# A layout of the gate matrix in DRAM that is contiguous by key, with a second staging buffer and four spill slots

**Profiler page.** How to read it: one execution, slowest core, us unless ns; L and a number is a source line. 1 busy time by engine, 2 the same in 40 slices (tenths; PEclk the granted TensorE clock), 3 DMA queues, 4 the chain that set the end, 5 groups by cost and what they waited for, 6 DMA issues and landing times.

```text
span 3008.4 us, 40272 instructions
## 1 busy us (share of the span) xinstructions
PE 2899.1 (96%) x13614; PEld 2437.7 (81%) x13614; DVE 1793.9 (60%) x2944; ACT 812.8 (27%) x1351; POOL 2170.7 (72%) x1223
## 2 busy tenths in 40 slices
PE   7999999999999999999999989999999998999997
PEld 6788877788887888888888889899998865778885
DVE  5578756221133888888890067676777667776611
ACT  3245223221011212121121133233232456232201
POOL 6843564577787698989987777878786551678876
PEclk9999999999999999999999999999999998999999
DMA  4211221233333345555545499999997320223331
GB/s 144 91 57 49 91 84 56 63 92 97 126 105 97 111 132 190 184 192 182 182 138 200 160 342 316 302 307 302 305 307 254 92 73 15 70 88 95 97 98 63
DMA packets 237070, 447.68 MB, mean 149 GB/s; under 512 B 120992, under 2 KB 137504, under 8 KB 235936
## 3 DMA queue, kind: packets, MB, share of 16 engines
q1 hardware_dynamic: 191792, 314.90, 33.4%
q0 software_dynamic: 24576, 67.20, 6.5%
q10 hardware_dynamic: 20592, 64.23, 5.5%
HBM read 385.44 MB, written 60.82 MB: 148 GB/s over the span
## 4 chain that ended last, share of the span: by engine, by line
PE 74%; POOL 14%; DVE 5%; issue 4%; DMA 1%; ACT 1%; POOLq 0%; DVEq 0%; ACTq 0%; SPq 0%
PE bank L680 18%; PE bank L682 17%; PE bank L681 17%; POOL v_rows L597 8%; POOL row_acts L605 5%; PE banks L680 2%; PE banks L682 2%; PE banks L681 2%; PE banks L831 2%; PE banks L980 2%; PE banks L793 1%; PE banks L795 1%; PE banks L794 1%; PE banks L896 1%; DMA v_rows<-weights,v_row_of_choice 1%
## 5 line engine op out<-in xcount | busy, mean ns | idle before, releaser
L547 POOL TENSOR_TENSOR w_hi<-w_raw,ones 128x1024 fp32r<-128x1024 f32 x364 | 696.9, 1915 | 656.0 <-PE bank L682 438.1
L549 POOL TENSOR_TENSOR w_lo<-w_raw,w_hi 128x1024 fp32r<-128x1024 f32 x364 | 893.8, 2455 | 28.6
L680 PE MATMUL bank<-h_hi,w_hi 128*128 128x512 f32 x2000 | 792.1, 396 | 8.1 <-DVE h_lo L1992 7.1
L682 PE MATMUL bank<-h_hi,w_lo 128*128 128x512 f32 x2000 | 779.5, 390 | 0.0
L681 PE MATMUL bank<-h_lo,w_hi 128*128 128x512 f32 x2000 | 778.5, 389 | 0.0
L680 PEld LDWEIGHTS bank<-h_hi,w_hi 128*128 128x128 f32 x2000 | 376.0, 188 | 92.5 <-DVE h_lo L1992 13.9
L682 PEld LDWEIGHTS bank<-h_hi,w_lo 128*128 128x128 f32 x2000 | 375.3, 188 | 80.2
L681 PEld LDWEIGHTS bank<-h_lo,w_hi 128*128 128x128 f32 x2000 | 376.0, 188 | 75.3 <-issue 2.2
L597 POOL DMA_INDIRECT v_rows<-weights,v_row_of_choice x256 | 297.2, 1161 | 78.0 <-issue 75.9
L1642 ACT ACTIVATE act_out_stage<-bank 128x512 f32<-128x512 f32 x128 | 76.6, 598 | 578.5 <-PE bank L682 501.9
L2537 DVE SCALAR_TENSOR_TENSOR token_sums<-v_rows,row_weights,token_sums 128x1024 f32<-128x1024 f32 x127 | 164.0, 1292 | 102.3 <-DMA v_rows<-weights,v_row_of_choice 96.9
(11 more groups left out here) (488 smaller groups left out, 5601.6 us busy)
## 6 DMA issues: line engine op xcount, KB each, us to landing
w_raw<-weights SPq DMA_DIRECT2D x430, 512.0 KB, 3.7
acts<-act_out_stage ACTq DMA_DIRECT2D x128, 256.0 KB, 2.9
v_raw<-weights SPq DMA_DIRECT2D x64, 512.0 KB, 5.2
gates<-gate_stage ACTq DMA_DIRECT2D x6, 4096.0 KB, 12.8
acts_in<-acts SPq DMA_DIRECT2D x128, 192.0 KB, 5.0
gates_in<-gates SPq DMA_DIRECT2D x128, 192.0 KB, 5.5
v_rows<-weights,v_row_of_choice POOLq DMA_INDIRECT x256, 4.4
resid<-x SPq DMA_DIRECT2D x4, 512.0 KB, 7.8
```

What stands on the lines that cost most here:

```text
L547: nc.gpsimd.tensor_tensor(w_hi[:, pair, :], w_raw[:, slot, :], one_col.to_broadcast((P, 1024)), ALU.mult).then_inc(hi_split, 1)
L549: nc.gpsimd.tensor_tensor(w_lo[:, pair, :], w_raw[:, slot, :], f32(w_hi[:, pair, :]), ALU.subtract).then_inc(split_done, 1)
L680: mm(out_, hi, rhs_hi, start=first, stop=False)
L682: return mm(out_, lo, rhs_hi, start=False, stop=last)
```

**Old kernel.**

| | before |
|---|---|
| median of 3 (lowest to highest) | 3009.84 us (3003.88 to 3011.19) |
| the profiled execution: its time / its span | 3010.22 us / 3008.4 us |
| PE busy, share of the span | 96% |
| POOL / DVE / ACT busy | 72% / 60% / 27% |
| DMA packets: all / under 512 B | 237,070 / 120,992 |
| chain that ended last: PE / POOL / DVE / issue | 74% / 14% / 5% / 4% |

**Reference program.**

```python
def peer_ffn(h, w_q, sub_keys, expert_u, expert_v):
    ...
    top_s, top_i = lax.top_k(s, PEER_TOPK)
    cand = top_s[:, :, 0, :, None] + top_s[:, :, 1, None, :]
    ...
    best_s, best_c = lax.top_k(cand.reshape(T, PEER_HEADS, PEER_TOPK * PEER_TOPK), PEER_TOPK)
    expert_idx = jnp.take_along_axis(
        cand_idx.reshape(T, PEER_HEADS, PEER_TOPK * PEER_TOPK), best_c, axis=-1)
    gates = jax.nn.softmax(best_s, axis=-1)
    ...
        u = jnp.take(expert_u, ib, axis=0)
        act = jax.nn.gelu(jnp.einsum('td,thkd->thk', xb, u).astype(jnp.float32))
        w = (gb * act).astype(xb.dtype)
        v = jnp.take(expert_v, ib, axis=0)
        return jnp.einsum('thk,thkd->td', w, v)
```

**Patch.** The gate matrix in DRAM is laid out by key, then row, then token. A store of a lot now writes runs of 64 tokens (256 B) and a read of one key takes runs of 384 tokens (1.5 KB); before, a store wrote 32 KB in one piece for each partition, and a read took six runs of 256 B for each. A second staging buffer is used by lots 2 and 4, each buffer has its own semaphore, and the activation spills go through four slots. Several semaphores are merged, and the sum over rows (`summed`) lies at another place.

```diff
+ACT_SLOTS = 4
+STAGE_OF_LOT = (0, 0, 1, 0, 1, 0)
...
-    act_out_s = place("act_out_stage", [P, 2, T], A0)
+    act_out_s = place("act_out_stage", [P, ACT_SLOTS, T], A0)
...
-    stage = place("gate_stage", [P, NKEYS, STAGED_TOKENS], A0 + 64 * KB)
+    stages = [place(f"gate_stage{n}", [P, NKEYS, STAGED_TOKENS], A0 + at * KB) for n, at in enumerate((64, 8))]
...
-    summed = place("token_sums", [P, 1024], A0 + 4 * KB)
+    summed = place("token_sums", [P, 1024], S1 + 8 * KB + 64)
...
-    gates = nc.dram_tensor("gates", (DB * LOTS, NKEYS, NKEYS, STAGED_TOKENS), F32, kind="Internal").ap()
+    gates = nc.dram_tensor("gates", (NKEYS, NKEYS, DT), F32, kind="Internal").ap()
...
+    def gates_written(n, lots=DB * LOTS):
+
+        return 16 * STAGE_OF_LOT[:lots].count(n)
...
-                sp.dma_start(g_in[:, slot, :].rearrange("p (b t) -> p b t", t=STAGED_TOKENS),
-                             gates[:, :, bass.ds(key, 1), :].rearrange("b k a t -> k b (a t)")).then_inc(key_in[u], 16)
+                sp.dma_start(g_in[:, slot, :], gates[bass.ds(key, 1), :, :].rearrange("a k t -> (a k) t")).then_inc(key_in[u], 16)
...
-        def key_act(e, p):
-
+        def key_act(e, slot):
+
+            p = slot % 2
             act.wait_ge(tile_done, c.due(tile_done))
-            act.wait_ge(act_spilled[p], c.due(act_spilled[p], 16, back=16))
-            fn(act_out_s[:, p, :], bank[p][:], ACT.Gelu_apprx_tanh).then_inc(acc_read_act, 1)
+            act.wait_ge(act_spilled[slot], c.due(act_spilled[slot], 16, back=16))
+            fn(act_out_s[:, slot, :], bank[p][:], ACT.Gelu_apprx_tanh).then_inc(acc_read_act, 1)
             act.wait_ge(acc_read_act, c.due(acc_read_act))
-            act.dma_start(acts[bass.ds(e, 1), :, :].rearrange("a p n -> (a p) n"), act_out_s[:, p, :]).then_inc(act_spilled[p], 16)
+            act.dma_start(acts[bass.ds(e, 1), :, :].rearrange("a p n -> (a p) n"), act_out_s[:, slot, :]).then_inc(act_spilled[slot], 16)
...
                     act.wait_ge(gate_read, c.due(gate_read, LOT_BATCHES))
-                    act.dma_start(gates[lot:lot + 1, :, :, :].rearrange("b k a t -> k (b a t)"),
-                                  stage[:].rearrange("p a t -> p (a t)")).then_inc(gates_out, 16)
+                    first, n = lot * STAGED_TOKENS, STAGE_OF_LOT[lot]
+                    act.dma_start(gates[:, :, first:first + STAGED_TOKENS].rearrange("a k t -> k a t"), stages[n][:]).then_inc(gates_out[n], 16)
...
-            if step % STEPS == 0 and step:
-                dve.wait_ge(gates_out, 16 * (step // STEPS))
+            lot = step // STEPS
+            n = STAGE_OF_LOT[lot]
+            if step % STEPS == 0 and gates_written(n, lot):
+                dve.wait_ge(gates_out[n], gates_written(n, lot))
```

More of the change, by code:

```diff
@@ L316, in build @@
     row_act_in = [sem(f"row_act_in{n}") for n in range(2)]
-    rows_placed, rows_weighted, row_summed, v_hi_ready = (sem(n) for n in (
-        "rows_placed", "rows_weighted", "row_summed", "v_hi_ready"))
+    rows_ready, row_summed, v_hi_ready = (sem(n) for n in ("rows_ready", "row_summed", "v_hi_ready"))
     raw_loaded = [sem(f"raw_loaded{n}") for n in range(RAW)]
@@ L322, in build @@
     key_in = [sem(f"key_in{n}") for n in range(AHEAD)]
-    act_spilled = [sem(f"act_spilled{n}") for n in range(2)]
+    act_spilled = [sem(f"act_spilled{n}") for n in range(ACT_SLOTS)]
+    gates_out = [sem(f"gates_out{n}") for n in range(2)]
     sp_passed, pool_passed, pe_passed, act_passed, dve_passed = (sem(n) for n in (
@@ L329, in build @@
         "consts_in", "tab_in", "masks_keys_lru_in", "cos_distance_in"))
-    gates_out, out_done = (sem(n) for n in ("gates_out", "out_done"))
+    out_done = sem("out_done")
     hi_split, split_done, hot_gated = (sem(n) for n in (
         "hi_split", "split_done", "hot_gated"))
-    choices_here, gate_copied, tok_summed = (sem(n) for n in ("choices_here", "gate_copied", "tok_summed"))
+    gate_copied, tok_summed = (sem(n) for n in ("gate_copied", "tok_summed"))
     tile_done, sq_used, lev_done, far_done, o_done = (sem(n) for n in (
@@ L356, in build @@
         "sb_exp", "df_exp", "df_pt_read", "df_o_read"))
-    dve_step, eps_set, ones_set, h_ready, bounds_shifted, f_done = (sem(n) for n in (
-        "dve_step", "eps_set", "ones_set", "h_ready", "bounds_shifted", "f_done"))
+    dve_step, consts_set, h_ready, bounds_shifted, f_done = (sem(n) for n in (
+        "dve_step", "consts_set", "h_ready", "bounds_shifted", "f_done"))
     decay_done, far_e_ready, lev_diff, far_ready, lev_ready, lev_read = (sem(n) for n in (
@@ L371, in build @@
     silu_done, gate_product, gate_hi = (sem(n) for n in ("silu_done", "gate_product", "gate_hi"))
-    down_summed, last_squared, sq_paired, last_gained, final_pool = (sem(n) for n in (
-        "down_summed", "last_squared", "sq_paired", "last_gained", "final_pool"))
+    last_by_act, last_by_pool = (sem(n) for n in ("last_by_act", "last_by_pool"))
     merged, bank_summed, conv_begun, ff_product, ff_hi_done, rstd_f_ready = (sem(n) for n in (
@@ L497, in load_unit @@
                 sp.dma_start(raw_slot(2 * u + half), weights[bass.ds(tile, 1), :, :].rearrange("a p n -> (a p) n")).then_inc(raw_loaded[u], 16)
-        sp.wait_ge(gates_out, c.due(gates_out, 16 * DB * LOTS))
+        for n in range(2):
+            sp.wait_ge(gates_out[n], gates_written(n))
         for g in range(NKEYS // GROUP):
-            for p in range(2):
-                sp.wait_ge(act_spilled[p], c.due(act_spilled[p], 16 * GROUP // 2))
+            for n in range(ACT_SLOTS):
+                sp.wait_ge(act_spilled[n], c.due(act_spilled[n], 16 * GROUP // ACT_SLOTS))
             def units(i, first=False):
@@ L523, in _ @@
         store(0, 2)
-        sp.wait_ge(final_pool, 2)
+        sp.wait_ge(last_by_pool, KT // 2 + 2)
         store(5, 7)
@@ L527, in _ @@
         store(2, 4)
-        sp.wait_ge(final_pool, 3)
+        sp.wait_ge(last_by_pool, KT // 2 + 3)
         store(7, 8)
@@ L539, in _ @@
         one_col = ones[:, 0:1]
-        pool.wait_ge(ones_set, c.due(ones_set))
+        pool.wait_ge(consts_set, 2)
         def split(slot, held=2):
@@ L602, in fetch_acts @@
             if n > 1:
-                pool.wait_ge(rows_weighted, n - 1)
+                pool.wait_ge(rows_ready, 1 + (n - 1))
             for j in range(n * CHUNK, n * CHUNK + CHUNK):
@@ L607, in fetch_acts @@
                     in_offset=bass.IndirectOffsetOnAxis(ap=act_row[:, j:j + 1], axis=0)).then_inc(row_act_in[n % 2], 16)
-        pool.wait_ge(rows_placed, 1)
-        pool.wait_ge(gates_out, 16 * DB * LOTS)
+        pool.wait_ge(rows_ready, 1)
+        for n in range(2):
+            pool.wait_ge(gates_out[n], gates_written(n))
         for j in range(HELD_ROWS):
             fetch_rows(j)
-        for p in range(2):
-            pool.wait_ge(act_spilled[p], 16 * NKEYS // 2)
+        for n in range(ACT_SLOTS):
+            pool.wait_ge(act_spilled[n], 16 * NKEYS // ACT_SLOTS)
         fetch_acts(0)
@@ L658, in _ @@
         for j in range(0, KT, 2):
-            pool.wait_ge(last_squared, j + 2)
-            nc.gpsimd.tensor_tensor(last_sq[:, j, :], last_sq[:, j, :], last_sq[:, j + 1, :], ALU.add).then_inc(sq_paired, 1)
+            pool.wait_ge(last_by_act, j + 2)
+            nc.gpsimd.tensor_tensor(last_sq[:, j, :], last_sq[:, j, :], last_sq[:, j + 1, :], ALU.add).then_inc(last_by_pool, 1)
         pool.wait_ge(rstd_f_ready, 2)
         for k in range(5, KT):
-            pool.wait_ge(last_gained, k + 1)
-            nc.gpsimd.tensor_tensor(final[:, k, :], resid[:, k, :], rstd[:], ALU.mult).then_inc(final_pool, 1)
+            pool.wait_ge(last_by_act, KT + k + 1)
+            nc.gpsimd.tensor_tensor(final[:, k, :], resid[:, k, :], rstd[:], ALU.mult).then_inc(last_by_pool, 1)
     @block.tensor
@@ L798, in group_tm @@
                 ins.then_inc(tile_done, 1)
-        pe.wait_ge(ones_set, c.due(ones_set))
+        pe.wait_ge(consts_set, 2)
         fresh_fm(16, 4, 1, acc_read_act, also_read=4)
@@ L1365, in down @@
                     if last and p == 1 and n < KT - 1:
-                        ins.then_inc(down_summed, 1)
+                        ins.then_inc(bank_summed, 1)
                 ins.then_inc(tile_done, 1)
@@ L1374, in _ @@
         for j in range(0, KT, 2):
-            pe.wait_ge(sq_paired, j // 2 + 1)
+            pe.wait_ge(last_by_pool, j // 2 + 1)
             ins = mm(bank[0][:], ones[:], last_sq[:, j, :], start=j == 0, stop=j == KT - 2)
@@ L1440, in root_table @@
             act.wait_ge(act_step, c.due(act_step))
-        act.wait_ge(eps_set, c.due(eps_set))
+        act.wait_ge(consts_set, 1)
         root_table()
@@ L1636, in shares @@
             fn(best_s[:], best_s[:], ACT.Exp).then_inc(best_exp, 1)
-        def key_act(e, p):
+        def key_act(e, slot):
+            p = slot % 2
             act.wait_ge(tile_done, c.due(tile_done))
-            act.wait_ge(act_spilled[p], c.due(act_spilled[p], 16, back=16))
```

(48 more changed lines are left out.)

**After the run.** Change in run time: +1.8%.

| | before | after |
|---|---|---|
| median (lowest to highest) | 3007.95 us (3003.88 to 3011.19, 4 runs) | 3059.11 us (3058.84 to 3065.52, 4 runs) |
| span of the profiled execution | 3008.4 us | 3057.1 us |
| last gate store starts | 1580.6 us | 1621.3 us |
| second pass, first row gather to last row sum | 1731.1 to 2325.6 us | 1781.4 to 2375.3 us |

The change makes the kernel slower: the ratio of the mean times is 1.0176, with a 95% interval of 1.0157 to 1.0195 (that of the medians is 1.0170). The second pass takes 594.5 us before (2325.6 - 1731.1) and 593.9 us after. It only begins 50.3 us later, so the whole loss lies in the first pass.

A forecast was written before the change was run, and what follows sets the result against it. The prediction took TensorE to bound the first pass and GpSimd's gathers the second. Its terms, -4 us at the second pass's ends and +5 us for the reused buffer, summed to near zero: 3007 us, range 2980 to 3045.

The forecast's parts named there:

- The second pass gains nothing from whole reads: Second pass: GpSimd's gathers and issue gaps, 583 us together, set the pace, so lighter reads shorten only its two ends.
- The estimated gain of 4 us at its ends: Second pass, both ends: each saves 2 of the 5.5 us a read takes to land, 4 us in all.
- A store lasts 25 to 38 us: First pass, gate stores: 16,384 runs cost two to three times today's 12.8 us, so each store lasts 25 to 38 us.
- Four slots and the second bank cover about five tiles, 27 us: First pass, spills queued behind a store: tiles of 5.4 us are covered, so a 27 us store costs TensorE next to nothing.
- VectorE's one wait for the reused buffer costs 5 us: First pass, lot 1 reusing lot 0's buffer: VectorE may wait 15 us once, about half reaching TensorE; entered as +5 us.
- The strongest way to the other side: First pass: 256 B writes cost four times, 50 us a store; six TensorE stalls of about 20 us, 3125 us; slower overall: 0.32.

**Why the prediction was wrong.**

The main cause of the measured outcome is this: a store of 16,384 runs holds the next DMA instruction that ScalarE issues on the same queue for 16 us, and because ScalarE starts nothing else meanwhile, the gelu that frees TensorE's PSUM banks comes too late, six times. With the stores of five of the six lots cut in four, at the same number and size of runs, the kernel took 3017.16 us instead of 3059.11 (1.0026 of before). With the old layout put back and all else of the change kept it took 3010.01 us (1.0000).

The sum of the loss agrees. TensorE waited 38.5 us for ScalarE's gelu in six waits. Behind each wait its granted clock was 0.50, and 7 to 14 matmuls started 0.43 us apart instead of 0.23; counted from these starts that loses 1.4 to 3.0 us a time, 12.3 us in all. Together that is 50.8 us, and the second pass begins 50.3 us later. The Trainium skill ("TensorE: Matmul & The Clock Gate", Part 1) says that a clock gate halves the 2.4 GHz clock of an idle array; the trace agrees, with a granted clock of 0.50 behind the wait.

Point by point:

- **The second pass gains nothing from whole reads: right.** It takes 593.9 us instead of 594.5. The DMA share falls from 0.94 to 0.88 over it, and GpSimd's gathers, which set the pace by the prediction, take 466.71 us instead of 465.47. That the pass kept its length while the DMA share fell agrees with this; but no run quickened the gathers, so it is not shown that they set the pace. The estimated gain of 4 us at its ends did not come: a read of 1.5 KB runs landed in 5.9 us, one of 256 B runs in 5.5.
- **A store lasts 25 to 38 us: too long.** It took 19.1 us, half again as much as the 12.8 us of before. By the reasoning of the prediction so short a store should have cost next to nothing; it cost about 8 us.
- **"Four slots and the second bank cover about five tiles, 27 us": this is the step that failed.** It took the spills to be issued at once and to wait in the queue, so that ScalarE would be stopped only when it ran out of slots. So it was before, behind stores in pieces of 32 KB: ScalarE waited 45.8 us for slots in seven waits, and TensorE waited for ScalarE only 0.2 us in all. After the change it was the issue of the first spill behind the store that took 16.04 us instead of 0.34, and ScalarE never came to wait for a slot. The slots cover nothing then; only the two PSUM banks do, some 10 us. The layout alone, with two slots and one buffer, gave the same ratio of 1.0176 as the whole change, and TensorE's wait was 38.5 us against 38.7.
- **VectorE's one wait for the reused buffer costs 5 us: not seen as a loss.** The prediction's own working, half of a wait of 15 us, gives 7.5 and not the 5 of its sum. VectorE waited 9.3 us there, and with one buffer for all lots 46.6 us in five waits, at no measurable cost.
- **The strongest way to the other side named the right place and the wrong mechanism.** It had stores of 50 us, each of which would stall TensorE for about 20 us, for 3125 us. The stall came at stores of 19 us already and was 6 to 8 us long.

That the runs themselves, and not their places, make the hold was shown by a store with the old order of addresses and gaps of 256 B between the runs: its hold was 15.9 us, and the kernel took 3060.18 us. The Trainium skill ("DMA: Bandwidth & Descriptors", Anatomy of one DMA — SWDGE (gpsimd) path) says of the DMAs that GpSimd issues that many descriptors (orders to move one piece each) can be emitted before their cost shows; no run here tried such a store from GpSimd. From ScalarE 16,384 runs show, and not on the store, which is issued in 0.40 us, but on the instruction behind it.

The hold is of ScalarE's queue alone: the sync engine's own DMA instructions were issued in 0.33 us during each of the six. It lasts about as long as the store moves. In the trace's packet records the first store's runs start from 1140.6 us and end at 1158.3 us, and at the end of the six holds 959 to 1,679 of the 16,384 have still to start. The time that a store takes is not enough for a hold, since the one of 12.8 us in 32 KB pieces held nothing. What stays open is what keeps back what: whether the making of descriptors holds up the transfer, or a full transfer the making of descriptors. No run took the two apart.

**What to carry to other kernels.**

When a layout moves small runs from one side of a transfer to the other, ask which engine issues the side that gets them and what stands next in that engine's program. An asynchronous store of many runs is not free for its issuer: the next DMA on its queue can be held almost as long as the store lasts (16 of 19 us here), and more staging slots do not help, because the engine never gets as far as using them. Cutting five of the six stores into pieces, with work of the issuer between them, gave 42 of the 51 us back here. A queue whose issuer has nothing urgent behind the store would be another way: the sync engine's DMA instructions were not held here, but a store from its queue was not tried.

**What the runs showed of the hardware.**

- 16,384 runs of 256 B in one store of 4 MB held the next DMA instruction of ScalarE's queue for 15.4 to 16.3 us; with 128 pieces of 32 KB for the same bytes the next one took 0.34 us. A store in four quarters of 4,096 runs with work between them held the four instructions behind them for 1.16 to 5.01 us each, 7.51 to 15.87 us in sum. The sync engine's DMA instructions beside a whole store took 0.33 us, as without it.
- Writing in 256 B runs took 19.1 us instead of 12.8 for 4 MB. The Trainium skill ("DMA: Bandwidth & Descriptors", Why small descriptors are slow) states an overhead of 27% for descriptors of 256 B, 3 of 11 cycles; an estimate from that page's 11 cycles over the 8 without overhead is 38% more time. The time to landing rose by 49%.
- Reading 192 KB in 768 runs of 256 B or in 128 of 1.5 KB made no difference that can be seen: 5.5 and 5.9 us to landing, and 6.8 and 6.4 us in two other runs with the one and the other. DMA was busy 0.94 and 0.88 of the time in that stretch, and its length was the same (594.5 and 593.9 us): the high DMA share was no sign that these transfers bound it.
- TensorE's granted clock fell from 1.00 to 0.50 within each of the six times, 5.9 to 7.8 us long, in which it stood idle, and was back at 1.00 some 3.0 to 6.1 us after it had started again.
